# Convolution taps on VectorE: the first pair of channel tiles gathered in SBUF, started one input pair earlier, and a new order of taps between the input tiles

**Profile.** The page is one execution under the profiler, slowest core; times in us unless marked ns, Lnnn a source line. Parts: engine busy times, 40 slices in busy tenths (PEclk is TensorE's granted clock), DMA queues, the critical chain, the costliest instruction groups (busy, mean ns, idle before and its releaser), DMA issues.

```text
span 2369.3 us, 35384 instructions
## 1 busy us (share of the span) xinstructions
PE 2311.9 (98%) x13666; PEld 1864.1 (79%) x13666; DVE 1108.4 (47%) x1870; ACT 982.3 (41%) x1671; POOL 1105.5 (47%) x952
## 2 busy tenths in 40 slices
PE   8999999999999999989999999999999999999998
PEld 6776678888867778869878888888787878888887
DVE  3446553113143887463334651652697333561562
ACT  5656652222256563444333231235665433322232
POOL 3433544444523342337525454445775625445344
PEclk9999999999999999999999999999999999999999
DMA  4211012222411210024212232222223212233222
GB/s 155 96 63 52 19 63 98 98 98 97 155 54 54 72 54 20 4 99 134 89 54 89 98 107 98 89 97 81 72 72 125 98 45 89 89 103 110 81 98 72
DMA packets 58479, 197.75 MB, mean 83 GB/s; under 512 B 6753, under 2 KB 11617, under 8 KB 57825
## 3 DMA queue, kind: packets, MB, share of 16 engines
q1 hardware_dynamic: 54000, 189.85, 23.8%
q10 hardware_dynamic: 4336, 5.96, 0.8%
HBM read 193.69 MB, written 2.10 MB: 83 GB/s over the span
## 4 chain that ended last, share of the span: by engine, by line
PE 52%; DVE 2%; POOL 1%; ACT 1%; issue 0%; DVEq 0%; POOLq 0%; ACTq 0%
PE ps L407 12%; PE ps L409 12%; PE ps L408 12%; PE ps L495 3%; PE ps L494 3%; PE ps L493 3%; PE ps L3225 1%; PE ps L3248 1%; DVE ps L3442 1%; POOL conv_y L3399 0%; PE ps L3455 0%; PE ps L3457 0%; PE ps L3456 0%; POOL w_lo L518 0%; PE ps L3235 0%
## 5 line engine op out<-in xcount | busy, mean ns | idle before, releaser
L517 POOL TENSOR_TENSOR w_lo<-raw,w_hi 128x512 fp32r<-128x512 f32 x342 | 448.4, 1311 | 899.9 <-ACT w_hi L509 899.9
L407 PE MATMUL ps<-ahead_hi,w_hi 128*128 128x512 f32 x1216 | 478.2, 393 | 0.3 <-DVE ahead_lo L784 0.3
L409 PE MATMUL ps<-ahead_hi,w_lo 128*128 128x512 f32 x1216 | 473.3, 389 | 0.0
L408 PE MATMUL ps<-ahead_lo,w_hi 128*128 128x512 f32 x1216 | 473.2, 389 | 0.0
L518 POOL TENSOR_TENSOR w_lo<-raw,w_hi 128x512 fp32r<-128x512 f32 x342 | 450.7, 1318 | 0.0
L509 ACT ACTIVATE w_hi<-raw 128x1024 fp32r<-128x1024 f32 x342 | 354.0, 1051 | 171.6 <-PE ps L495 90.3
L797 DVE TENSOR_TENSOR x_stream<-x_stream,ps 128x512 f32<-128x512 f32 x79 | 54.3, 688 | 459.7 <-PE ps L409 274.9
L407 PEld LDWEIGHTS ps<-ahead_hi,w_hi 128*128 128x128 f32 x1216 | 228.3, 188 | 50.2 <-issue 2.4
L408 PEld LDWEIGHTS ps<-ahead_lo,w_hi 128*128 128x128 f32 x1216 | 228.4, 188 | 49.3 <-issue 2.4
L409 PEld LDWEIGHTS ps<-ahead_hi,w_lo 128*128 128x128 f32 x1216 | 228.3, 188 | 47.6
L3590 ACT ACTIVATE ffn_s<-ps 128x512 f32<-128x512 f32 x44 | 26.4, 600 | 322.1 <-DVE ps L3618 322.1
(11 more groups left out here) (496 smaller groups left out, 4611.1 us busy)
## 6 DMA issues: line engine op xcount, KB each, us to landing
raw<-in_wall SPq DMA_DIRECT2D x346, 512.0 KB, 3.3
x_stream<-in_x SPq DMA_DIRECT2D x8, 256.0 KB, 5.3
out_y<-x_stream SPq DMA_DIRECT2D x16, 128.0 KB, 1.9
lora_a<-in_lora_a ACTq DMA_DIRECT2D x1, 1280.0 KB, 10.7
dist<-in_consts SPq DMA_DIRECT2D x1, 1088.0 KB, 8.0
lora_b<-in_lora_b ACTq DMA_DIRECT2D x1, 1024.0 KB, 5.2
mem<-in_mem SPq DMA_DIRECT2D x1, 1024.0 KB, 4.7
gwb<-in_lora_b SPq DMA_DIRECT2D x1, 1024.0 KB, 6.4
```

The source lines that it names most:

```text
L407: pe.matmul(out, hi, src.hi[:, t, 0:width], start=first, stop=False)
L408: pe.matmul(out, hi, src.lo[:, t, 0:width], start=False, stop=False)
L409: return pe.matmul(out, lo, src.hi[:, t, 0:width], start=False, stop=last)
L517: e.tensor_tensor(self.w.lo[:, s, 0:512], self.raw[:, s, 0:512], as_float(self.w.hi[:, s, 0:512]), ALU.subtract)
```

**Old kernel.**

| what | before |
|---|---|
| median of 3 runs | 2369.77 us (2369.59 to 2373.05) |
| profiled execution | 2371.05 us, its span 2369.3 us |
| TensorE busy in the span | 2311.9 us (98%) |
| VectorE, ScalarE, GpSimd busy | 1108.4, 982.3, 1105.5 us |
| convolution inputs, 1642.2 to 1754 us: TensorE, VectorE, GpSimd busy | 108.87, 74.73, 71.13 of 111.80 us |
| 1754 to 1839 us (last inputs, memory keys, layer norm): the same | 80.15, 65.93, 55.20 of 85.00 us |
| VectorE tap into the bank (L3442), x152 | 100.9 us busy, 750 ns each |
| GpSimd addition into `conv_y` (L3399), x32 | 1296 ns each (median) |

**Computes.**

```python
def conformer_conv(h, w_in, b_in, dw, dw_b, ln_g, ln_b, w_out, b_out):
    D = h.shape[-1]
    u = h @ w_in + b_in
    u = u[..., :D] * jax.nn.sigmoid(u[..., D:])
    u = causal_dwconv(u, dw) + dw_b          # 31 taps for each channel
    u = jax.nn.silu(layernorm(u, ln_g, ln_b))
    return u @ w_out + b_out
```

**Modification.** For channel tiles 0 and 1 VectorE no longer adds its 19 taps onto TensorE's bank. It gathers them in a new SBUF tile, `own`, begun by a `tensor_scalar` with the bias; then one addition joins `own` to `conv_y` and a last one joins TensorE's bank. These 42 operations (40 before) need no bank until the last, so 16 of them stand after channel tile 0's `u`, where none stood, and 16 after channel tile 1's, where 10 stood. The first 16 places are all channel tile 0's; the two channel tiles then alternate. The six other channel tiles keep their operations; only their places differ. 28 operations are left for the memory keys' stage, where 42 were.

```diff
     PAIR_OPS = 2 * (TAPS - PE_TAPS - POOL_TAPS + 1)
-    BOUNDS = (0, 0, 10, 28, 40, 58, 80, 98, 118)
+    DVE_TAPS = TAPS - PE_TAPS - POOL_TAPS
+    OWN_OPS, ALONE = 2 * (DVE_TAPS + 2), 16
+    BOUNDS = (0, 16, 32, 42, 60, 78, 98, 116, 134)
...
+        self.own = at(24).tile("conv_own", 2, T)
...
-        k.advance(KD * (TAPS - PE_TAPS - POOL_TAPS), "taps_added")
+        k.advance(KD * self.DVE_TAPS + 2, "taps_added")
...
                                ALU.add, ALU.mult).then_inc(self.free.sem, 2)
+        if f == 0:
+            v.wait_ge(self.padz.sem, self.padz(1))
+        v.wait_ge(self.free.sem, self.free(2 * f + 2 + RING))
         self.taps_vector(v, self.BOUNDS[f], self.BOUNDS[f + 1])
 
+    def own_place(self, m, step):
+
+        steps, alone = self.OWN_OPS // 2, self.ALONE
+        if m == 0:
+            return step if step < alone else alone + 2 * (step - alone)
+        return alone + 2 * step + 1 if step < steps - alone else steps + step
+
+    def own_added(self, m, step):
+
+        at, last = self.own_place(m, step), self.DVE_TAPS + 1
+        return at + 1 - sum(1 for n in range(2) if self.own_place(n, last) < at)
+
+    def own_step(self, v, m, step):
+
+        k, own, y = self.k, self.own[:, m, :], self.y[:, m, :]
+        t = PE_TAPS + POOL_TAPS + step
+        if step:
+            v.wait_ge(self.added.sem, self.added(self.own_added(m, step - 1)))
+        if step == 0:
+            v.tensor_scalar(own, self.u[:, m, t:t + T], self.tap(m, t), k.vec("cdw_b", m), ALU.mult, ALU.add
+                            ).then_inc(self.added.sem, 1)
+        elif step < self.DVE_TAPS:
+            v.scalar_tensor_tensor(own, self.u[:, m, t:t + T], self.tap(m, t), own, ALU.mult, ALU.add
+                                   ).then_inc(self.added.sem, 1)
+        elif step == self.DVE_TAPS:
+            v.wait_ge(self.pooled.sem, self.pooled((POOL_TAPS - 1) * (m + 1)))
+            v.tensor_tensor(y, y, own, ALU.add).then_inc(self.added.sem, 1)
+        else:
+            v.wait_ge(self.summed.sem, self.summed(m + 1))
+            v.tensor_tensor(y, y, k.ps[:, m, :], ALU.add).then_inc(self.kept.sem, 1)
+
     def taps_vector(self, v, first, last):
 
-
         k = self.k
-        for pair, n in (divmod(at, self.PAIR_OPS) for at in range(first, last)):
-            base = pair * (self.PAIR_OPS - 2)
+        for at in range(first, min(last, self.OWN_OPS)):
+            for m in range(2):
+                for step in range(self.DVE_TAPS + 2):
+                    if self.own_place(m, step) == at:
+                        self.own_step(v, m, step)
+        for pair, n in (divmod(at - self.OWN_OPS, self.PAIR_OPS) for at in range(max(first, self.OWN_OPS), last)):
+            pair += 1
+            base = 2 * self.DVE_TAPS * pair + 2
             m, t = 2 * pair + n % 2, PE_TAPS + POOL_TAPS + n // 2
             bank = k.ps[:, m % 4, :]
             if t == TAPS:
...
-        self.taps_vector(v, self.BOUNDS[KD], 4 * self.PAIR_OPS)
+        self.taps_vector(v, self.BOUNDS[KD], self.OWN_OPS + 3 * self.PAIR_OPS)
```

**After the run.** The changed kernel takes 2393.7 us, the median of four runs (2392.31 to 2396.97), beside 2369.68 us for the kernel before in the same comparison: a ratio of 1.01 with a 95% interval of 1.0087 to 1.0112. It is 24.0 us slower, where 13.2 us were forecast (2383 against 2369.77) and 2390 us was the upper end of the range.

What follows compares the result with a forecast made beforehand. The prediction took TensorE, 98% busy, to bound the kernel. Its terms, +7.8 +5.5 +2 -1.5, summed to +13.8 us, for a forecast of 2383 us, 2373 to 2390 in 8 of 10 cases.

Steps and rivals of the forecast that it cites:

- the work taken out of the memory keys' stage is worth nothing: Memory keys' stage: the fourteen operations taken out, about 10 us, are not on the path, since VectorE waits there anyway.
- VectorE and GpSimd take turns on two-operand SBUF operations: New taps beside GpSimd: each pair of operations, one per engine, takes about 1.75 us because both read two SBUF operands.
- The first delay: After the first u: operations paired with GpSimd's hold up the scaling of tiles 2 and 3; TensorE's taps start 7.8 us later.
- The second delay: After the second u: 16 operations, about 9 paired, last 20 us; u_lo of channel tile 2 comes 5.5 us late for TensorE.
- The slower clock of TensorE behind the waits: After the gaps in TensorE's work: its slower clock costs perhaps 2 us.
- the new places from channel tile 3 on only give back 1.5 us: Later places: the shorter list at channel tile 5 gives back about 1.5 us.
- The other side: Engines meet seldom, first delay 2 us at most, shorter lists give it back: 2369 us; within 0.2% got 0.12.

**Why the prediction was too low.**

The main cause of the 24 us is twofold, and each half was taken out by itself. With the gathered taps in PSUM, so that VectorE's operation reads one SBUF operand instead of two, the convolution's stage was 12.64 us shorter; with only the places of the later pairs put back, it was 11.71 us shorter. Together they are 24.35 us, and with both edits the stage took 174.32 us, against 174.37 before the change and 198.74 after it, and the whole kernel was level with the kernel before (ratio 1.0001, 0.999 to 1.0011). The stage lengths come from one trace each. By the medians of the whole kernel the two halves are less sharp: with the first edit alone it took 2383.08 us and with the second alone 2383.85, each still 0.6% above the kernel before with an interval of some 0.2% either way, so that each is worth 8 to 11 us, give or take about 5. That both are needed, and that together they are all of the loss, stands by either measure. The forecast saw the first half and not the second.

**That the work taken out of the memory keys' stage is worth nothing: right.** Fourteen operations, about 10 us of VectorE, left it, and VectorE's wait for the layer norm's sums grew from 4.71 to 11.05 us; another 3.59 us it now waits for a bank in the same stage. Nothing was waiting for VectorE there.

**That VectorE and GpSimd take turns on two-operand SBUF operations: right, and about right in size.** The forecast took the rate of about 1.75 us for a pair (one operation of each engine) from an earlier stage of the trace. After the change 15 operations took 19.93 us and GpSimd's instructions 1.7 us instead of 1.3; with the accumulator in PSUM it was 11.84 us and 1.30 us, and the busy time of VectorE in the whole kernel fell from 1130.3 to 1111.7 us. The Trainium skill (GPSIMD Engine Reference, the table of its first section) names contention with VectorE instructions that have two SBUF inputs, and the Trainium skill (VectorE: DVE Perf Modes, the section on two Vector instructions with no wait between them) has GpSimd sharing the interface through which VectorE reads the second of two SBUF inputs. The runs agree that two SBUF inputs bring the turns: with the accumulator in PSUM, the same operations in the same places, they ended; and an addition beside a busy GpSimd took 1.66 us with two SBUF operands and 0.69 us with one and a PSUM bank, both with the result in SBUF. Through which interface the operands go the runs do not show.

**The first delay, 7.8 us at the taps of channel tile 1, because sixteen operations stand ahead of the scaling of the next two input tiles: right.** The scaling of input tiles 2 and 3 started at 1669.51 (1669 forecast), and TensorE's wait grew from 2.27 to 10.18 us, by 7.9.

**The second delay, 5.5 us at the taps of channel tile 2: too large.** It was 2.29 us. Nine of the sixteen operations were taken as paired with GpSimd's. The sixteen ran from 1672.44 to 1690.26, 17.8 us instead of 20, and ended 3.7 us before the 1694 of the forecast: eight of the first nine were short, because GpSimd had little to do until 1678, and only the last seven (11.36 us) met it throughout. (In the run with only the later places put back this wait was 3.40 us, as fewer matmuls ahead of it were slow.)

**The slower clock of TensorE behind the waits, 2 us: too small.** Compared with the same places before, it came to 5.0 us in the trace, of which 1.2 us are behind the first wait and 3.9 us behind two waits that the forecast did not have. It is not a fixed price of a wait: with only the later places put back, a first wait of the same 10.18 us was followed by seven slow matmuls, and the 1.1 us saved went into the next wait. In the 20 us around the longest wait the granted clock was 0.66: part of them at the lower of the two levels, 1.2 GHz, until a dozen matmuls after the wait (0.43 us from one to the next, then 0.24). Before the change the same matmuls followed a wait of 2.27 us, and six were slow instead of twelve.

**That the new places from channel tile 3 on only give back 1.5 us: wrong, and this is the step that failed.** For these places the forecast had one term only, that the list after channel tile 5's `u` (the input of its taps) is shorter and gives back 1.5 us; it put nothing for a wait. It went by how many operations stand there and not by which they are. Operation 42 of the new list begins the pair of channel tiles 2 and 3, and it now stands after channel tile 3's `u`. TensorE makes channel tile 3's bank only after input tile 8, one input tile later. So VectorE did one operation, stood idle for 7.83 us until 1716.85, then had 17 operations to work off, and only at 1728.04 scaled input tiles 8 and 9. `u` of channel tile 4 came late, and TensorE stood 5.36 us before its taps. The next pair met the same with the bank of channel tile 5: VectorE stood idle for 4.60 us, and TensorE then waited 4.03 us before the taps of channel tile 6, where 0.54 us was before. With these places put back both long waits went, 11.71 us of the stage, and the first one of 10.18 us stayed, so they are no echo of it. In the old list each later pair began one `u` later, when both banks were made. Nor could the shorter list have given back 1.5 us: the only wait of TensorE behind it was those 0.54 us.

**The other side, that the two engines seldom meet and the kernel stays at 2369 us: did not happen.** They met at nearly every operation from 1655 to 1669 and again from 1679 to 1690.

The first half was forecast at 7.8 + 5.5 + 2 = 15.3 us. With only the later places put back the stage was 12.66 us longer than before the change. So the forecast was 2.6 us too high there, and this hid a part of the 11.7 us that it lacked in the second half.

**What to carry to other kernels.**

Moving an accumulator from PSUM to SBUF frees a bank and removes a wait, but it also gives the vector instruction a second SBUF operand, and each such instruction then waits its turn beside a busy GpSimd: here 15 of them took 19.93 us instead of 11.84. Look in the trace for the same pair of instruction kinds side by side before counting on the short duration, and prefer an idle PSUM bank. When a static order of work is cut anew, check for each piece not only how long it is but whether what its first instructions wait for is there by then: an in-order engine that waits keeps everything behind it waiting too, here the scaling that feeds TensorE. And ask first what there is to win: with both costs taken out the kernel took 2367.7 us beside 2368.06, so starting the first taps early brought nothing, as TensorE had hardly waited for VectorE before.

**What the runs showed of the hardware that was not expected.**

One chain of dependent VectorE operations is slower than two chains in turn. With PSUM accumulators and one channel tile only, 15 operations took 11.84 us, 0.79 us from one to the next; with two channel tiles in turn, 18 took 11.94 us before, 0.66 us each, with each instruction as long as 0.75 us in both cases. In turn, an instruction starts before its neighbour has ended; where each waits for the one just before it that overlap is gone, 0.13 us each time. With the accumulators in PSUM that put 15 x 0.13 = 2 us into the first place of the list, and makes the gathering of a single channel tile the dearer order even without GpSimd.

Two SBUF operands are not the only way to meet GpSimd. The `tensor_scalar` that begins a gathering has one tensor operand, in SBUF. It took 0.55 us where it ran alone, and 1.43 us at channel tile 1, where GpSimd's `u_lo` ran beside it. With its result in PSUM it took 0.81 us at the same place.
